# Eight sample rows through a feed-forward block: samples stationary, weights moving in four column groups

### What is the reference?

```python
def swiglu(h, w_gate, w_up, w_down):
    return (jax.nn.silu(h @ w_gate) * (h @ w_up)) @ w_down
...
x = x + swiglu(rms_norm(x, g_ffn[i]), w_ffn_gate[i], w_ffn_up[i], w_ffn_down[i])
...
h = rms_norm(x, g_mix[i])
qkv = (h @ w_qkv).reshape(b, t, 3, SB_HEADS, SB_HD)
```

### What does the change do?

The blocks of the ring become [128, 8, 512]: gate and up in chunks of 512 columns (the last has 256), down in two halves of 512 columns with three blocks of 8, 8 and 6 row tiles each, query in two halves. That is 20 blocks of up to 2 MB in 7 slots, with 2 KB (1 KB in the last chunk) contiguous in DRAM.

All blocks that belong to one piece of output form a group: 12 groups of gate and up, 2 of down, 2 of query. `sum_up` multiplies a group. The stationary operand is now the samples' block k, padded with zeros to 32 columns, and the weights move. Row tile k goes to column group k % 4, that is to PSUM partitions 32 x (k % 4) on, so that each column group holds a part of the sum over k. ACT (even groups) or DVE (odd groups) copies the bank to SBUF (`s_parts`). `turn` then multiplies it with `pick`, a 128x8 matrix that is four identities of 8 rows one above the other at 32 rows' distance: this adds up the four parts and turns rows to columns at once, four matmuls of eight columns for a group of 512. For the query, `pick` is stationary and the parts move, so the result stays as rows. GpSimd clears `hs` and `hid` and builds `pick` at the start of the phase. Everything else of the program is as it was.

```diff
-AHEAD = 8
+AHEAD = 7
+LANES = 4
...
+            def keep(eng, n):
+                eng.wait_ge(s.used, groups[n][3][-1] + 1)
+                if n >= 2:
+                    eng.wait_ge(s.turned, n - 1)
...
+            @block.gpsimd
+            def _(pool):
+                pool.memset(hs[:, :, :], 0.0).then_inc(s.made, 1)
+                pool.memset(hid[:, :, :], 0.0).then_inc(s.made, 1)
+                pool.tensor_tensor(pick[:, :], g.ident[:, 0:NS], g.ident[:, 32:32 + NS], ALU.add).then_inc(s.made, 1)
+                for n in range(2, LANES):
+                    pool.wait_ge(s.made, n + 1)
+                    pool.tensor_tensor(pick[:, :], pick[:, :], g.ident[:, 32 * n:32 * n + NS], ALU.add).then_inc(s.made, 1)
...
+                for n in range(0, NG, 2):
+                    kind, c, w, _ = groups[n]
+                    if kind == "down" and c == 0:
+                        act.wait_ge(s.turned, turned_after["gate"])
+                        act.activation(sil[:, :], ps[:, 2, 0:NF], ACT.Silu).then_inc(s.silu, 1)
+                    if kind == "query" and c == 0:
+                        norm(1)
+                    keep(act, n)
+                    act.activation(part[:, 0, 0:w], ps[:, 0, 0:w], ACT.Copy).then_inc(s.kept_act, 1)
...
+                dve.wait_ge(s.made, 3 + LANES - 2)
                 norm(0, COL["g_ffn"])
...
+                for n in range(1, NG, 2):
+                    kind, c, w, _ = groups[n]
+                    keep(dve, n)
+                    dve.tensor_copy(part[:, 1, 0:w], ps[:, 1, 0:w]).then_inc(s.kept_dve, 1)
...
+                def sum_up(n):
+                    kind, c, w, members = groups[n]
+                    if n >= 2:
+                        kept(pe, n - 2)
+                    deep = FF_T if kind == "down" else DT
+                    for m in members:
+                        pe.wait_ge(s.w_in[m % AHEAD], 16 * (m // AHEAD + 1))
+                        for o in range(depth(m)):
+                            k = blocks[m][1] + o
+                            lane = k % LANES
+                            x = hid if kind == "down" else hs
+                            last = pe.matmul(ps[32 * lane:32 * lane + 32, n % 2, 0:w], x[:, k, :], place(m)[:, o, :],
+                                             start=k < LANES, stop=k >= deep - LANES, skip_group_check=True)
+                        last.then_inc(s.used, 1)
+
+                def turn(n):
+                    kind, c, w, _ = groups[n]
+                    kept(pe, n)
+                    if kind == "query":
+                        last = pe.matmul(ps[0:NS, 6 + c // 512, :], pick[:, :], part[:, n % 2, :], start=True, stop=True)
+                    else:
+                        bank = {"gate": 2, "up": 3, "down": 4}[kind]
+                        for o in range(w // P):
+                            f = c // P + o
+                            last = pe.matmul(ps[:, bank, f * NS:(f + 1) * NS], part[:, n % 2, o * P:(o + 1) * P], pick[:, :], start=True, stop=True)
+                    last.then_inc(s.turned, 1)
+
                 norm(0)
-                for n, (kind, at) in enumerate(blocks):
...
+                for n in range(NG):
+                    kind, c, w, _ = groups[n]
+                    if c == 0 and kind in ("down", "query"):
+                        turn(n - 1)
+                        if kind == "down":
+                            pe.wait_ge(s.gated, 1)
+                        else:
+                            norm(1)
+                    sum_up(n)
+                    if n and not (c == 0 and kind in ("down", "query")):
+                        turn(n - 1)
+                turn(NG - 1)
```

More of the change, by code:

```diff
@@ L712, in _, with depth @@
                         last.then_inc(s.product, 1)
-AHEAD = 8
+AHEAD = 7
+LANES = 4
 def samples_ahead(nc, g, d, ps, score):
+    chunks = [(c, min(512, FF - c)) for c in range(0, FF, 512)]
     blocks = []
[L721 to L724, removed]
+    for c, w in chunks:
+        blocks += [("gate", 0, c, w), ("up", 0, c, w)]
+    for c in range(0, D, 512):
+        blocks += [("down", k, c, 512) for k in range(0, FF_T, DT)]
+    blocks += [("query", 0, c, 512) for c in range(0, D, 512)]
+    groups = []
+    for n, (kind, k, c, w) in enumerate(blocks):
+        if k == 0:
+            groups.append((kind, c, w, []))
+        groups[-1][3].append(n)
+    NG = len(groups)
+    turned_after = {kind: max(n for n, x in enumerate(groups) if x[0] == kind) + 1 for kind in ("gate", "up", "down", "query")}
     NF = FF_T * NS
+    def depth(n):
+        kind, k, c, w = blocks[n]
+        return min(DT, FF_T - k) if kind == "down" else DT
     with ExitStack() as mem:
@@ L742, in place @@
[L742 to L753, removed]
+                return weight_blocks(d.w_ffn_down[0], FF_T)[:, k:k + depth(n), c:c + w]
@@ new lines, in source, with kept @@
+            matrix = {"gate": d.w_ffn_gate[0], "up": d.w_ffn_up[0], "query": d.w_qkv_sb[0]}[kind]
+            return weight_blocks(matrix, DT)[:, :, c:c + w]
+        with phase(nc, ("w_in", AHEAD), "used", "kept_act", "kept_dve", "turned", "made", "squared", "summed", "rooted",
+                   "inverted", "scaled", "normed", "silu", "gated", "added", "copied", "stored") as (s, block):
+            def kept(eng, n):
+                eng.wait_ge(s.kept_dve if n % 2 else s.kept_act, n // 2 + 1)
+            def keep(eng, n):
+                eng.wait_ge(s.used, groups[n][3][-1] + 1)
+                if n >= 2:
+                    eng.wait_ge(s.turned, n - 1)
@@ L770, in norm @@
                     act.wait_ge(s.summed, r + 1)
-                    act.activation(rms[:, :], ps[:, 0, 0:NS], ACT.Sqrt, scale=1.0 / D, bias=g.epsc[:, 0:1]).then_inc(s.rooted, 1)
+                    act.activation(rms[:, :], ps[:, 5, 0:NS], ACT.Sqrt, scale=1.0 / D, bias=g.epsc[:, 0:1]).then_inc(s.rooted, 1)
                 norm(0)
[L774 to L779, removed]
+                for n in range(0, NG, 2):
[7 more added lines that the diff above has]
+                    act.activation(part[:, 0, 0:w], ps[:, 0, 0:w], ACT.Copy).then_inc(s.kept_act, 1)
+                for half in range(2):
+                    act.wait_ge(s.turned, NG - 1 + half)
+                    act.activation(qrow[:, half * 512:(half + 1) * 512], ps[0:NS, 6 + half, :], ACT.Copy, scale=HD ** -0.5).then_inc(s.copied, 1)
             @block.vector
```

57 lines of the change are left out of this document (20 added, 37 removed).

### What did one profiled run look like?

How to read it: one execution, slowest core, us unless ns; L and a number is a source line. 1 busy time by engine, 2 the same in 40 slices (tenths; PEclk the granted TensorE clock), 3 DMA queues, 4 the chain that set the end, 5 groups by cost and what they waited for, 6 DMA issues and landing times. The chain is left out here.

```text
span 4780.7 us, 66556 instructions
## 1 busy us (share of the span) xinstructions
PE 3939.6 (82%) x27652; PEld 3329.9 (70%) x27652; DVE 1980.8 (41%) x2090; ACT 1152.6 (24%) x1699; POOL 1086.6 (23%) x543
## 2 busy tenths in 40 slices
PE   7970766668768989999997987688887778999998
PEld 6960655557558967777775987344465567999998
DVE  1028555541241008999997001455531432111112
ACT  3122122220221012111111211676731132111111
POOL 2213111011100006777774210000000102222221
PEclk9995777679867569999998998899998779999999
DMA  3100000011014625666665111677742101111111
GB/s 110 49 17 7 5 6 4 6 56 64 27 70 133 176 79 175 231 224 225 228 222 174 40 43 65 227 284 276 284 155 74 72 14 40 45 49 45 49 45 63
DMA packets 346650, 496.68 MB, mean 104 GB/s; under 512 B 24182, under 2 KB 257923, under 8 KB 345848
## 3 DMA queue, kind: packets, MB, share of 16 engines
q1 hardware_dynamic: 231264, 423.19, 25.5%
q10 hardware_dynamic: 115096, 69.29, 4.8%
HBM read 465.77 MB, written 26.68 MB: 103 GB/s over the span
## 5 line engine op out<-in xcount | busy, mean ns | idle before, releaser
L597 POOL TENSOR_TENSOR k_ring<-k_ring,query_rows 128x1024 f32<-128x1024 f32 x192 | 554.8, 2910 | 219.3 <-DMA k_ring<-in_cache_sb_k 219.0
L414 POOL TENSOR_TENSOR w_lo<-w_raw,w_hi 128x1024 fp32r<-128x1024 f32 (+1 forms) x78 | 168.5, 2164 | 1392.9 <-ACT w_hi L392 1392.9
L710 PE MATMUL ps<-h_ffn_hi,w_hi 128*128 128x344 f32 (+1 forms) x1760 | 445.6, 351 | 29.5 <-DVE w_lo L561 14.4
L710 PE MATMUL ps<-h_ffn_lo,w_hi 128*128 128x344 f32 (+1 forms) x1760 | 442.4, 349 | 0.0
L710 PE MATMUL ps<-h_ffn_hi,w_lo 128*128 128x344 f32 (+1 forms) x1760 | 441.1, 348 | 0.0
L608 ACT ACTIVATE w_hi<-w_raw 128x1024 fp32r<-128x1024 f32 (+1 forms) x136 | 140.8, 1036 | 1138.9 <-PE ps L710 975.6
L710 PEld LDWEIGHTS ps<-h_ffn_hi,w_hi 128*128 128x128 f32 x1760 | 309.3, 189 | 67.9 <-DVE w_lo L561 20.3
L710 PEld LDWEIGHTS ps<-h_ffn_lo,w_hi 128*128 128x128 f32 x1760 | 312.0, 189 | 27.9
L710 PEld LDWEIGHTS ps<-h_ffn_hi,w_lo 128*128 128x128 f32 x1760 | 309.1, 188 | 28.0
L651 DVE TENSOR_REDUCE cache_logits<-k_ring 128x16 f32<-128x1024 f32 x256 | 297.0, 1216 | 28.1 <-POOL k_ring L597 25.9
L561 POOL TENSOR_TENSOR w_lo<-w_raw,w_hi 128x1024 fp32r<-128x1024 f32 (+1 forms) x68 | 158.6, 2332 | 603.0 <-ACT w_hi L608 603.0
(11 more groups left out here) (490 smaller groups left out, 7513.0 us busy)
## 6 DMA issues: line engine op xcount, KB each, us to landing
k_ring<-in_cache_sb_k SPq DMA_DIRECT2D x256, 512.0 KB, 4.9
v_ring<-in_cache_sb_v SPq DMA_DIRECT2D x256, 512.0 KB, 6.2
w_raw<-in_w_ffn_gate ACTq DMA_DIRECT2D x44, 512.0 KB, 3.9
w_raw<-in_w_ffn_up ACTq DMA_DIRECT2D x44, 512.0 KB, 3.9
w_raw<-in_w_ffn_down ACTq DMA_DIRECT2D x40, 512.0 KB, 3.6
w_raw<-in_w_in_ab SPq DMA_DIRECT2D x22, 512.0 KB, 3.8
ahead_w<-in_w_ffn_gate SPq DMA_DIRECT2D x11, 1024.0 KB, 6.5
ahead_w<-in_w_ffn_up SPq DMA_DIRECT2D x11, 1024.0 KB, 5.3
```

The lines of the kernel that those rows point to most:

```text
L414: pool.tensor_tensor(W[m % 2].lo[:, :, :], raw[m % 2][:, :, :], W[m % 2].hi[:, :, :].bitcast(F32), ALU.subtract).then_inc(s.w_low, 1)
L597: pool.tensor_tensor(kring[:, m % KR, :], kring[:, m % KR, :], qrows[:, m // PAGES % 2, :], ALU.mult).then_inc(s.pool_prod, 1)
L710: last = pe.matmul(ps[:, (q % slots) * nb + n, 0:w], wp, xp[:, n * w:(n + 1) * w], start=k == 0 and a == 0, stop=k == kt - 1 and a == 2)
```

### How long did it take before?

| | us |
|---|---|
| median of 3 runs | 4782.32 |
| lowest, highest | 4782.18, 4784.47 |
| the profiled execution | 4782.48 |
| its span | 4780.7 |
| TensorE busy (matmul) | 3939.6, 82% |
| VectorE busy | 1980.8, 41% |
| ScalarE busy | 1152.6, 24% |
| GpSimd busy | 1086.6, 23% |
| `samples_ahead`, first weight DMA to next phase's first DMA | 1504.32 to 1762.38 |

### Did it help?

Run time went down by 3.2%.

| | before | after |
|---|---|---|
| median, us (runs) | 4783.40 (4) | 4636.76 (4) |
| lowest, highest | 4782.18, 4791.66 | 4631.75, 4641.16 |
| profiled execution, span | 4782.48, 4780.7 | 4639.81, 4637.3 |
| the stage, first weight DMA to next phase's first DMA | 258.1 | 118.0 |

The ratio is 0.9684, 95% interval 0.967 to 0.9697: 3.2% faster. Against 4782.3 that is 4631, and 4624 to 4637; the forecast was 4645. The stage itself gained 140.0 us where 136.9 were forecast. What the forecast missed by is mostly outside the stage.

A forecast was written before the change was run, and what follows sets the result against it. TensorE bound the stage, reloading 128x128 weights for every 8 columns; after the change transfers at 370 GB/s plus a bare end bound it. TensorE ending 136.4 us earlier plus 0.5 for a copy: 4782.3 - 136.9, forecast 4645, range 4634 to 4661.

The forecast's parts named there:

- The bound before, and the lanes: Old stage bound by TensorE, not transfers; four 32-column matmuls share one slot, a block taking 5.5 us cold, 3.1 warm.
- The flow: Weight transfers of the changed stage: 38.75 MB at 370 GB/s take 104.7 us, the floor that the change leaves.
- One sign of the prediction: Weight queue: gaps in its issues, SP waiting for TensorE after the first seven blocks, would show the flow step wrong.
- The bare end: After the last down block, uncovered, half clock assumed: TensorE ends at 1621.4 instead of 1757.8; full clock 4.8 us less.
- Costs put at nothing: PSUM copies, GpSimd's setup, Silu table load and the ring of 7 are covered; uncovered copies would cost 11 us.
- what follows is the same work from the same start: Phases behind the stage's closing barrier: no later stage takes back the gain of 136.9 us.
- the forecast case: Whole program ends at 4640 to 4650 us, chance 0.48.
- the fast rival: Stage's transfers at 387 GB/s and full clock at the end: 4636 us; chance 0.14 for 4634 to 4640.
- The slower one: Column groups do not overlap and the clock stays at 1.2 GHz: 45 us slower, 4828; chance 0.02.
- The flow at 348: Transfers limited as by 1 KB packets: 6.7 us later, 4652; chance 0.22 together with drained lanes, for 4650 to 4657.
- Lanes that drain between rounds: Cold TensorE loses 0.3 us at each of 40 rounds, 12 us: 4652; shares the 0.22 with flow near 348.
- 358 GB/s rival: Transfers held to the skill page's HBM limit per core: flow 108.2 us, result 3.5 us later, 4649; chance 0.08.

The follow-up runs named there:

- fillers: Changed kernel plus early turn of down's first half and seven rounds of dummy 512-column matmuls in TensorE's waits: medians 4634.32 and 4641.73 us.

### Why was the prediction right or wrong, point by point?

- **The bound before, and the lanes.** Right. One lane at full clock was priced at 8.2 us per block and a gain of 92; it took 7.96 and gained 92. Four lanes were priced at 3.67 and 1.9 us per block with the change of form; 3.57 and 1.85 were measured. That four lanes are needed was not claimed, and two do as well at full clock.
- **The flow.** Right as the bound, mis-sized: 387 GB/s instead of 370. Pieces 4 to 12 KB apart in DRAM run as fast as pieces that lie one behind the other, and the sparing of 17 GB/s had no ground but caution. The last block of down was used 93.7 us after the stage's start instead of 97.2, the last byte moved at 102.7 instead of 106.4. The limit of about 358 GB/s from HBM per core that the Trainium skill gives (DMA: Bandwidth & Descriptors, Specifications) was passed here, with this one core at work: 387 stood for nearly 100 us. One sign of the prediction was badly chosen: SP did wait for TensorE after the first seven blocks (10 times, 26.9 us), as it must when a full ring frees a slot at each use, and the flow had no gap for it.
- **The bare end.** Right, with some luck in the first profile. From the last block of down to TensorE's end 19.9 us were worked out and 20.2 measured, but two terms were off by 0.8 or 0.9 us and cancel: rounds and change of form 3.05 instead of 3.85, turns 3.6 (3.4), norm 5.3 (5.3), query 8.3 (7.4), since the clock rose only in the second query block's last matmuls. The range between this and a full clock, 4.8 us, was also right: the end took 20.2, 17.3 and 17.5 us in the three profiles of after, the stage came out at 118.0, 115.2 and 115.5, and at 112.3 with the clock held.
- **Costs put at nothing.** Right: GpSimd's five instructions (two memsets and three sums; the prediction calls one a product) end 1.7 us after the stage's start, the copies (0.69 and 0.60 us) lie beneath turns or sums but for some 0.1 us ahead of the last turn, and three slots did as well as seven.
- **The sum.** Stage 140.0 instead of 136.9, and 141.6 as a mean of three profiles.
- **What failed** is the step "what follows is the same work from the same start", by which the gain of the stage was taken for that of the program and everything outside it was put at nothing. With it fell the range, whose bounds, 4634 and 4661, held only what the stage's own terms could do. By the ratio the result is 4631, below its low end. By the means of all executions the gain is 149.7 us instead of 136.9. Of the 12.8 us between, 4.7 lie in the stage, by the faster flow and by ends that were granted more clock; these alone would have given 4641, which is in the forecast case. The other 8 lie outside it, and their cause is open: single executions of one program range from 4773.7 to 4800.8, and kernels with the same work outside the stage differ there by up to 14 us. A term of its own, 0 with 8 us to either side, set against the fast rival's 4636, would have put the low end near 4628. The first profile of before even showed nothing of it, since three runs within 2.3 us looked like a quiet program.
- **Rivals.** The slower one needed lanes in series at half clock. The half clock came, in parts of the stage, but the lanes overlapped at either clock: two rounds took 3.57 us at 0.50, where eight matmuls in series would have taken 13.7. The fast rival, given 0.14, came half true: the flow was at 387, and the clock was up in part of the end in two profiles of three. The flow at 348 is what 1 KB pieces give. Lanes that drain between rounds by 0.3 us: not seen, since 3.57 less two rounds of 1.71 leaves 0.15, the change of form. The 4649 of the 358 GB/s rival belongs to the first share of the chances (4640 to 4650), not to the second, where the prediction has it.

### What carries over to other kernels?

A matmul whose moving side has eight columns pays for loading its stationary side; put the few rows on the stationary side and let the weights stream, and check first, at half clock as well as at full, whether one, two or four column groups bring the work below the transfers, since beyond that they bring nothing. Load weights in contiguous pieces of 2 KB rather than 1 KB if the flow is to be the bound; larger ones were not tried. And forecast a program, not a stage: for a stage that is 5% of a long program, the range needs a term for all that the change doesn't touch, taken from several profiles of the same program and, where there are some, of programs that differ from it elsewhere.

### What did the runs show of the hardware that I had not expected?

- The flow from HBM by size of the contiguous piece, with the queue full: 512 B 291 (1572 to 1576 in the run with smaller pieces; 282 in the earlier trace rows), 1 KB 348, 2 KB 387 GB/s, the last also for rows 11 KB apart.
- The granted clock was 0.50 with 8-column matmuls back to back for 225 us, 1.00 with one lane of 512 columns, 1.00 with two lanes and waits of 0.81 us, and 0.50 to 0.84 in the stretches of the changed kernel, with four lanes and longer waits. The form that can do the work faster was granted less clock.
- The attention's pace differs between programs whose instructions for it are the same: 509.1 us in three profiles of after, 516.3 and 516.1 with fillers; before gave 511.1, 509.4 and 511.0.
